# Weighted sums of two scoring pairs per visit, with five relu buffers

### Which function is being tuned?

```python
def block(args):
    qb, iqb, iwb, bid = args
    t_idx = bid * Q_BLOCK + jnp.arange(Q_BLOCK)
    rel = jax.nn.relu(jnp.einsum('bthd,bsd->bths', iqb, ik).astype(jnp.float32) * (IDX_DIM ** -0.5))
    score = jnp.einsum('bth,bths->bts', iwb.astype(jnp.float32), rel)
    causal = key_pos[None, :] <= t_idx[:, None]
    score = jnp.where(causal[None], score, -jnp.inf)
    _, sel = lax.top_k(score, topk)
    ...
    logits = jnp.einsum('btngd,btsnd->btngs', qg, k_sel).astype(jnp.float32) * (B_HEAD_DIM ** -0.5)
    logits = jnp.where(valid[:, :, None, None, :], logits, -jnp.inf)
    p = jax.nn.softmax(logits, axis=-1).astype(v_sel.dtype)
    o = jnp.einsum('btngs,btsnd->btngd', p, v_sel)
    return o.reshape(bsz, Q_BLOCK, B_WIDTH)
```

### What was edited?

The weighted sums of two pairs (four steps) are issued in one visit of eight matmuls, and five relu buffers are used in turn in place of three. The copy of a finished score chunk is issued one step later. To find room, the count pass writes its unread bytes over the indexer weights of blocks that have been scored (only the last block writes elsewhere, over two of the relu buffers), and the weights are stored in the order of the visits. The small tile lmin moves.

```diff
--- before.py
+++ after.py
@@ -247,7 +247,8 @@
         assert m.top == s1_top
         S1 = m.tile("S1", [SEQ], F32)
         l1_top = m.top
-        self.wsel = m.tile("wsel", [NB * 4, 4, 32], BF16)
+        wsel = m.tile("wsel", [NB * 512], BF16)
+        self.wsel = wsel.rearrange("p (n a b) -> p n a b", n=NB * 4, a=4)
         self.relu = [m.tile(f"relu{i}", [2, 512], BF16) for i in range(2)]
         self.iqb = [m.tile(f"iqb{i}", [16, 64], BF16) for i in range(2)]
         l0_top = m.top
@@ -265,6 +266,8 @@
         n_top = m.top
         negm0 = m.tile("negm0", [SEQ], BF16)
         p_top = m.top
+        m.top = n_top + 4 * KB
+        self.lmin = m.tile("lmin", [512], F32)
         m.top = r_top + 84 * KB
         negm1 = m.tile("negm1", [SEQ], BF16)
         assert m.top == n_top
@@ -273,14 +276,14 @@
         self.negm = [negm0[:, 0:SEQ // 2], negm0[:, SEQ // 2:SEQ]] * 2 + [negm1, negm0] * 2
         self.Pb = [m.tile(f"P{i}", [512], BF16) for i in range(4)]
         junk_top = m.top
-        self.junkb = m.tile("junkb", [SEQ // 2], BF16).bitcast(mybir.dt.uint8)
-        m.top = junk_top
-        self.lmin = m.tile("lmin", [512], F32)
-        m.top = junk_top + 4096
+        relu23 = m.tile("relu23", [SEQ // 2], BF16)
+        self.relu += [relu23[:, k * 1024:(k + 1) * 1024].rearrange("p (a b) -> p a b", a=2) for k in range(2)]
+        self.junk = [wsel.bitcast(mybir.dt.uint8)] * (NB - 1) + [relu23.bitcast(mybir.dt.uint8)]
+        assert m.top == junk_top + 4096
         self.qb.append(m.tile("qb1", [8, 128], BF16))
         self.zr = [m.tile(f"zr{i}", [512], BF16) for i in range(2)]
         zr_top = m.top
-        self.relu.append(m.tile("relu2", [2, 512], BF16))
+        self.relu.append(m.tile("relu4", [2, 512], BF16))
 
         m.top = zr_top
         self.zr += [m.tile(f"zr{i}", [512], BF16) for i in range(2, 4)]
@@ -823,7 +826,7 @@
         ps = self.bank(self.banks.of(("iw", f)))
         for i in range(4):
             n = 4 * f + i
-            e.tensor_tensor(out=self.wsel[:, 4 * n:4 * n + 4, :, :], in0=ps[:, i * 128:(i + 1) * 128].rearrange("p (j c) -> p j c", j=4).unsqueeze(2).to_broadcast([128, 4, 4, 32]), in1=self.pick.unsqueeze(1).to_broadcast([128, 4, 4, 32]), op=ALU.mult).then_inc(self.DVE.mark("wsel", n), 1)
+            e.tensor_tensor(out=self.wsel[:, 4 * self.pos(n):4 * self.pos(n) + 4, :, :], in0=ps[:, i * 128:(i + 1) * 128].rearrange("p (j c) -> p j c", j=4).unsqueeze(2).to_broadcast([128, 4, 4, 32]), in1=self.pick.unsqueeze(1).to_broadcast([128, 4, 4, 32]), op=ALU.mult).then_inc(self.DVE.mark("wsel", n), 1)
 
     def sp_q(self, e):
 
@@ -960,7 +963,7 @@
             given = 0
             for n, (c, p) in enumerate(self.idx_steps(i)):
                 order.append(("idx", i, n))
-                if p == 0 and c > 0:
+                if p == 1 and c > 0:
                     order.append(("S", i, c - 1))
                 if p % 2 == 1:
                     step()
@@ -1166,14 +1169,16 @@
         if p % 2 == 1:
             if n + 1 < len(steps):
                 self.pe_pair(e, i, n + 1)
-            if p == 1:
+        if p % 4 == 3:
+            if p == 3:
                 b, before = self.banks.take(("score", i, c), (self.ACT, "S", i, c), 6)
                 if before:
                     e.wait_ge(*before[0].at(*before[1:]))
             b = self.bank(6)
             e.wait_ge(*self.ACT.at("relu", i, n, 1))
-            for j in range(4):
-                m = e.matmul(b[32 * j:32 * j + 32, :], lhsT=self.wsel[:, 4 * i + j, p // 2, :], rhs=self.relu_of(i, n - 1 + j % 2)[:, j // 2, :], start=(p == 1), stop=(p == 7 and not last))
+            for back in (2, 0):
+                for j in range(4):
+                    m = e.matmul(b[32 * j:32 * j + 32, :], lhsT=self.wsel[:, 4 * self.pos(i) + j, (p - back) // 2, :], rhs=self.relu_of(i, n - back - 1 + j % 2)[:, j // 2, :], start=(p == 3 and back == 2), stop=(p == 7 and back == 0 and not last))
             m.then_inc(self.PE.mark("wsum", i, n), 1)
         if p == 7 and last:
             e.wait_ge(*self.CM.at("all"))
@@ -1182,16 +1187,16 @@
             m.then_inc(self.PE.mark("masked", i), 1)
 
     def act_relu(self, e, i, n):
-        back = self.step_back(i, n, 3)
+        back = self.step_back(i, n, 5)
         if back:
-            e.wait_ge(*self.PE.at("wsum", back[0], back[1] | 1))
+            e.wait_ge(*self.PE.at("wsum", back[0], back[1] | 3))
         for sub in range(2):
             e.wait_ge(*self.PE.at("prod", i, n, sub))
             e.activation(out=self.relu_of(i, n)[:, sub, :], in_=self.bank(self.prod_bank(i, n, sub)), func=AF.Relu).then_inc(self.ACT.mark("relu", i, n, sub), 1)
 
     def relu_of(self, i, n):
 
-        return self.relu[(self.idx_base(i) + n) % 3]
+        return self.relu[(self.idx_base(i) + n) % 5]
 
     def act_tab(self, e, i):
 
@@ -1244,7 +1249,7 @@
         for k in range(NIT):
             e.wait_ge(*DVE.at("mid", i, k - 1))
             e.tensor_scalar(out=ends, in0=self.wtab[:, 2 * k + 2:2 * k + 4], scalar1=mid, scalar2=None, op0=ALU.add).then_inc(DVE.mark("ends", i, k), 1)
-            e.tensor_scalar(out=self.junkb[:, 0:nk], in0=Sv, scalar1=mid, scalar2=0.5 - TOPK, op0=ALU.is_ge, op1=ALU.add, accum_out=cnt).then_inc(DVE.mark("cnt", i, k), 1)
+            e.tensor_scalar(out=self.junk[self.pos(i)][:, 0:nk], in0=Sv, scalar1=mid, scalar2=0.5 - TOPK, op0=ALU.is_ge, op1=ALU.add, accum_out=cnt).then_inc(DVE.mark("cnt", i, k), 1)
             e.wait_ge(*DVE.at("cnt", i, k))
             e.scalar_tensor_tensor(out=mid, in0=cnt, scalar=ends[:, 0:1], in1=ends[:, 1:2], op0=ALU.max, op1=ALU.min).then_inc(DVE.mark("mid", i, k), 1)
         e.wait_ge(*DVE.at("mid", i, NIT - 1))
```

### What did one profiled run look like?

How to read it: one execution, slowest core, us unless ns; L and a number is a source line. 1 busy time by engine, 2 the same in 40 slices (tenths; PEclk the granted TensorE clock), 3 DMA queues, 4 the chain that set the end, 5 groups by cost and what they waited for, 6 DMA issues and landing times.

```text
span 1720.4 us, 31238 instructions; the slowest of 8 cores (1705.4 to 1720.4 us)
## 1 busy us (share of the span) xinstructions
PE 1635.2 (95%) x9916; PEld 823.3 (48%) x10080; DVE 885.1 (51%) x1397; ACT 909.5 (53%) x1825; POOL 391.6 (23%) x526
## 2 busy tenths in 40 slices
PE   2999999999999999999999899999999999999999
PEld 2777754444443434335356454444444444444444
DVE  3888634268996994999999202234311111121121
ACT  3888633688888988888888554935010100101000
POOL 0244564411110222001001110136322222222100
PEclk8999999999999999999999999999999999999999
DMA  9656975699824234242310866173686355484682
GB/s 215 215 197 204 214 120 98 109 146 147 116 33 54 34 50 57 50 74 39 58 27 8 120 129 76 27 109 47 99 122 94 49 83 94 74 160 98 126 189 78
DMA packets 181612, 173.69 MB, mean 101 GB/s; under 512 B 24272, under 2 KB 166864, under 8 KB 176848
## 3 DMA queue, kind: packets, MB, share of 16 engines
q0 software_dynamic: 130416, 94.87, 41.1%
q1 hardware_dynamic: 46144, 67.36, 13.3%
q10 hardware_dynamic: 4896, 9.46, 1.6%
HBM read 248.17 MB, written 18.35 MB: 155 GB/s over the span
## 4 chain that ended last, share of the span: by engine, by line
PE 82%; DVE 6%; DMA 4%; issue 4%; ACT 3%; POOL 1%; DVEq 0%; ACTq 0%; POOLq 0%; SPq 0%
PE ps L368 47%; PE ps L1071 14%; PE ps L1160 4%; PE ps L1273 4%; PE ps L1287 4%; PE ps L1271 3%; PE ps L1176 2%; DVE junkb L1247 2%; DVE xs L601 1%; PE ps L455 1%; DMA wkv<-w_in 1%; DMA wbr<-w_m 1%; DMA gate_rows<-zr 1%; ACT relu L1190 1%; DVE bis L1246 1%
## 5 line engine op out<-in xcount | busy, mean ns | idle before, releaser
L1247 DVE TENSOR_SCALAR_CACHE_REDUCE junkb<-S,bis 128x512 uint8<-128x512 f32 (+7 forms) x160 | 417.0, 2606 | 0.2 <-issue 0.2
L368 PE MATMUL ps<-hT,wl 128*128 128x512 bf16 x1506 | 347.0, 383 | 5.6 <-DMA wbr<-w_m 3.2
L1190 ACT ACTIVATE relu<-ps 128x512 bf16<-128x512 f32 x576 | 300.9, 604 | 60.2 <-PE ps L1160 59.3
L1071 PE MATMUL ps<-hT,wf 128*128 128x512 bf16 x1227 | 291.8, 381 | 7.2 <-issue 5.9
L368 PEld LDWEIGHTS ps<-hT,wl 128*128 128x128 bf16 x1536 | 151.0, 98 | 188.2 <-issue 11.2
L1859 ACT ACTIVATE sg<-ps 128x512 f32<-128x512 f32 x64 | 38.2, 597 | 336.1 <-PE ps L368 336.1
L1886 DVE TENSOR_TENSOR sg<-ps,sg 128x512 f32<-128x512 f32 x64 | 44.3, 692 | 285.1 <-PE ps L368 282.3
L1071 PEld LDWEIGHTS ps<-hT,wf 128*128 128x128 bf16 x1280 | 115.0, 98 | 149.4 <-issue 32.6
L1305 ACT ACTIVATE P<-ps 128x512 bf16<-128x512 f32 x288 | 161.6, 603 | 10.6 <-PE ps L1287 1.2
L1287 PEld LDWEIGHTS ps<-Vt,P 128*128 128x128 bf16 x1152 | 87.4, 98 | 63.8 <-issue 5.5
L368 PE MATMUL ps<-wl,mergedT 128*128 128x512 bf16 x502 | 111.6, 382 | 3.1 <-POOL mergedT L1816 2.6
(11 more groups left out here) (209 smaller groups left out, 2012.4 us busy)
## 6 DMA issues: line engine op xcount, KB each, us to landing
x<-xall SPq DMA_DIRECT2D x32, 1024.0 KB, 5.8
wl<-w_in POOLq DMA_DIRECT2D x14, 2048.0 KB, 20.7
wf<-w_in POOLq DMA_DIRECT2D x24, 1024.0 KB, 9.6
wq<-w_in POOLq DMA_DIRECT2D x4, 2048.0 KB, 23.7
wf<-w_mkv POOLq DMA_DIRECT2D x8, 1024.0 KB, 16.3
wl<-w_out POOLq DMA_DIRECT2D x4, 2048.0 KB, 19.1
xo<-xown SPq DMA_DIRECT2D x32, 256.0 KB, 8.1
y<-ot ACTq DMA_DIRECT2D x32, 256.0 KB, 4.3
```

The lines of the kernel that those rows point to most:

```text
L368: i = e.matmul(self.bank(b)[:, 0:n], lhsT=lhs(k), rhs=rhs(k), start=(k == 0), stop=(k == kc - 1))
L1071: i = e.matmul(b, lhsT=w[:, k, wc:wc + 128], rhs=self.hT[:, k, hs], start=(k == 0), stop=(k == 15))
L1190: e.activation(out=self.relu_of(i, n)[:, sub, :], in_=self.bank(self.prod_bank(i, n, sub)), func=AF.Relu).then_inc(self.ACT.mark("relu", i ...
L1247: e.tensor_scalar(out=self.junkb[:, 0:nk], in0=Sv, scalar1=mid, scalar2=0.5 - TOPK, op0=ALU.is_ge, op1=ALU.add, accum_out=cnt).then_inc(DV ...
```

### What were the times without the change?

| what | value |
|---|---|
| median of 3 runs | 1720.66 us (1720.35 to 1727.36) |
| profiled execution | 1721.96 us |
| its span on the slowest core | 1720.4 us (cores 1705.4 to 1720.4) |
| TensorE matmul busy | 1635.2 us (95%) |
| VectorE busy | 885.1 us (51%) |
| ScalarE busy | 909.5 us (53%) |
| relu of the products, L1190 | 300.9 us busy, 576 instructions |
| count pass, L1247 | 417.0 us busy, 160 instructions |
| chain that ended last | 82% TensorE, 6% VectorE, 3% ScalarE |

### Faster or slower?

New time over old: 0.996, so close to no change.

In the runs that belong together, the changed kernel took 0.996 of the time of the kernel before, with a 95% interval of 0.9941 to 0.9978. Of the 1720.66 us measured first that is 6.9 us less (1720.66 x 0.004, interval 3.8 to 10.2), or 1713.8 us. Over all runs, 12 of each kernel, the medians are 1718.1 us for the changed kernel and 1724.7 for the kernel before, without the runs in which the cores of one die had a lower clock (three of the changed kernel, one of the kernel before). The kernel before was thus slower over all its runs than in its first three, so the ratio is what is compared with the forecast. The profiled executions took 1721.96 us before and 1714.47 us after, a difference of 7.5 us.

A forecast was written before the change was run, and what follows sets the result against it. The prediction took TensorE to bound the kernel where the change acts. Saving 72 x 0.11 = 7.9 us from 1720.7, with little taken back, gave 1712.8 us, range 1704 to 1720.

The forecast's parts named there:

- TensorE bounds the kernel in scoring: Steady scoring: TensorE runs products, sums and fills without a wait, 2.96 us per two pairs; relu waits total 2.3 us.
- A set of tiled matmuls pays about 0.11 us for its change of shape: TensorE's products and sums: each tiled set pays about 0.11 us; eight sums take 0.55 us instead of twice 0.33.
- 72 groups at 0.11 make 7.9 us: Scoring in eight blocks: of 144 pairs' groups of sums, 72 go, saving 7.9 us on TensorE's path.
- ScalarE and VectorE take little back: Beside TensorE: ScalarE waited 41.9 us for products, VectorE's mask cost TensorE 1.1 us; count pass bytes cost nothing.
- The fifth relu buffer covers the longer hold: Relu buffers in scoring: a fifth one covers the longer hold until the joined sums are done; no separate size given.
- The slower case: Scoring: sums 0.22 us later per group delay ScalarE, then TensorE; 16 us less 7.9 gained, 1728 us; chance of slower 0.06.
- The absolute time: Whole kernel: 1720.7 us before less 7.9 us gives 1712.8 us.
- the chance that the gain would pass 0.5%: Whole kernel: chance 0.42 for faster by over 0.5%, against 0.52 for within 0.5%.

### Why was the prediction right?

The kernel became faster by 0.4%, and the cause is that TensorE changes the shape of its matmuls less often. Products use tiles of 64 rows, the weighted sums tiles of 32 columns, and the fills the full array. With every other group of sums joined to the next, two scoring pairs have five changes instead of six and took 5.81 us instead of 5.92. With the sums put back pair by pair and the rest of the change kept, the kernel took 0.9997 of the time before (0.9983 to 1.0011): nothing of the gain was left.

- *TensorE bounds the kernel in scoring.* Right. In the steady stretch it ran products, sums and fills without a gap, and each 0.11 us taken from that row shortened the pitch of the pairs by as much.
- *A set of tiled matmuls pays about 0.11 us for its change of shape.* The price was right, but it was put down to tiled sets alone: each change costs it, also the one back to full width. This made no difference to the forecast, as joining two sets saves one change by either count. Eight sums in a row last 0.55 us from start to start, as forecast, and two sets of four lasted 0.33 each. With one fill put between the two sets, the visit and its wait being the same, two pairs took 6.03 us, 0.22 more for two more changes, where a price on tiled sets alone would give 0.11. A change of weights without a change of shape cost nothing: full-width matmuls of two kinds that alternate started 0.21 to 0.22 us apart, like those of one kind. The Trainium skill has a rule for this, in "TensorEngine Tiling (Array Packing)", under Key Properties: "Changing tiling mode (not just tile) drains the TensorE". By that rule joining sets of one mode saves and splitting them costs, and the traces agree, at 0.11 us a change. The same list says that different tiles can run in parallel; the four sums in four quarters of the partitions, which last one matmul plus that change (0.33 us), agree too.
- *72 groups at 0.11 make 7.9 us.* The term was right within what can be measured: 6.9 us by the ratio (3.8 to 10.2). From the causal-mask matmul of the fourth block visited to that of the last, 52 groups, the median core gained 6.7 us, and each core 6.6 to 6.9. Of the 6.7, 5.7 is 0.11 for each group, and 1.0 is waiting that the forecast did not have, mostly for ScalarE's exponentials where an attention starts (4.3 us before, 3.4 after).
- *ScalarE and VectorE take little back.* Right in the outcome, wrong in two readings. TensorE's products waited 1.4 us for relu before and 1.2 after. The forecast added 0.9 us of waits at the fills, and named 1.1 us of waiting for VectorE's mask; both come from missing matmul records. On a core whose trace is complete the fills waited for nothing, and the 1.1 us is 0.90 us of waiting for ScalarE's exponentials and one unrecorded matmul of 0.22. Neither entered the sum. The count pass, which now writes over used weights, was busy 417.1 us against 417.0.
- *The fifth relu buffer covers the longer hold.* It does, but little hangs on it: with four buffers the kernel took 0.996 of the time before (0.9944 to 0.9976), as with five, and lost 2.4 us over the last four blocks.
- *The slower case, ScalarE held up by the later sums and TensorE by ScalarE, 1728 us.* It did not come (its own sum gives 1728.8). With five buffers ScalarE waited 53.7 us for products, and no wait for the sums shows. With four it waited 58.7 us for the sums and 14.3 for products: 39.4 us of this had been waiting for products, and of the other 19.3 at most 2.4 us reached TensorE over the last four blocks.
- *The absolute time.* The forecast of 1712.8 us started from 1720.7. The ratio puts the changed kernel at 1713.8 on that scale. Over all runs the kernel before had a median of 1724.7 us and not 1720.7, and the changed kernel 1718.1, so the forecast is right about the difference and less so about what one run takes.

The weakest step was the chance that the gain would pass 0.5%. An estimate of 0.46% lay just below that bound and the measured 0.4% below it too, with an interval (0.22% to 0.59%) that holds both sides.

### What carries over to other kernels?

Where TensorE bounds a stretch and alternates between full and tiled matmuls, count the changes of shape and price one by the distance between starts: the set's length less its share of full matmuls. Put sets of the same shape together, as far as buffers for their inputs allow, and check in the waiting time of the engines beside it whether the longer hold can be borne before paying for it with another buffer. A duration in the records, or a busy sum, does not show this cost, as neighbouring matmuls overlap; the time from one round of the loop to the next does. Before a wait in the rows is priced, compare the group's count with what the program issues, and look at a core whose trace is complete.

### What did the runs show of the hardware?

- A single full matmul of 512 columns between two sets of tiled ones occupied TensorE for 0.32 us, where one among its like takes 0.22. Between sums and fills a change cost about 0.11 us in either direction; the four products, before sums or before fills alike, lasted 0.58 to 0.59 us from start to start, 0.14 to 0.15 more than two matmuls.
- Inside a set of one shape a weight load ran 0.21 us ahead of its matmul, one full matmul of 512 columns; at a change of shape the first load started together with its matmul. Full-width matmuls with other weights, alternating, paid nothing (starts 0.21 to 0.22 us apart).
- VectorE wrote the unread output of a count pass over memory from which TensorE loads other weights, at no cost to either: 417.1 us of count passes against 417.0, and with the sums pair by pair TensorE took 394.9 us without its waits over the last four blocks, as before.
- Of 1280 fills, one trace held 1227 and the next 1280, and the missing ones looked like 0.16 us waits "for issue", 5.7 us in all. The distance between the starts of the products on either side, 2.96 us with or without the gap, tells such a hole from a wait. Cores whose traces held all 1280 took 402.5 to 402.6 us over the last four blocks, and so did the two cores whose traces held 1227. A missing record can also lend a wait to the wrong engine: 1.11 us put down to VectorE on one core was 0.90 us for ScalarE on another.
